# Encoder layer on eight cores: layer norm 0 interleaved with rotary rows and v, and recurrence states on GpSimd

**Profiler page.** One profiled execution on the slowest core, in us unless ns is written; L12 is line 12 of the kernel. 1 busy time (PEld: TensorE's weight loads), 2 busy tenths in 40 slices (PEclk: granted clock), 3 DMA queues, 4 the chain that ended last, 5 costly groups with the idle time before them and its releaser, 6 DMA issues.

```text
span 2983.3 us, 39658 instructions; the slowest of 8 cores (2968.5 to 2983.3 us)
## 1 busy us (share of the span) xinstructions
PE 2322.0 (78%) x12119; PEld 1853.2 (62%) x12119; DVE 1439.4 (48%) x2554; ACT 927.2 (31%) x1634; POOL 347.6 (12%) x630
## 2 busy tenths in 40 slices
PE   1168999887777869999537888899888899888720
PEld 1155444445677748879427777778777777777510
DVE  3443777753555534336541444444444444444455
ACT  2214777764566654443101111111111111111012
POOL 0000000000000000000002222222222222222100
PEclk9999999978777679999659999999999999999855
DMA  4111000001000022311528999999999999999501
GB/s 125 57 51 22 22 12 15 5 1 69 8 22 22 22 99 72 108 43 79 190 106 275 338 337 332 340 339 338 337 337 338 336 337 336 338 336 338 193 35 78
DMA packets 101874, 505.89 MB, mean 170 GB/s; under 512 B 13205, under 2 KB 14122, under 8 KB 66986
## 3 DMA queue, kind: packets, MB, share of 16 engines
q0 software_dynamic: 87840, 459.68, 48.2%
q1 hardware_dynamic: 13834, 43.68, 4.4%
HBM read 484.44 MB, written 16.78 MB: 168 GB/s over the span
## 4 chain that ended last, share of the span: by engine, by line
PE 56%; DMA 15%; DVE 13%; issue 8%; ACT 6%; DVEq 1%; POOL 1%; ACTq 0%; PEld 0%; PEldq 0%; SPq 0%; POOLq 0%
PE psum L1564 10%; DMA SR<-w_gate_up 10%; PE psum L305 8%; PE psum L1590 6%; DMA RB<-w_gate_up 4%; PE psum L404 4%; PE psum L1037 4%; DVE acc L1685 3%; PE psum L391 3%; PE psum L377 3%; PE psum L1577 3%; PE psum L229 2%; PE psum L1540 2%; DVE FA L172 1%; PE psum L1551 1%
## 5 line engine op out<-in xcount | busy, mean ns | idle before, releaser
L1564 PE MATMUL psum<-RB,SR 128*128 128x256 f32 x3280 | 454.1, 293 | 55.7 <-DMA SR<-w_gate_up 54.4
L1564 PEld LDWEIGHTS psum<-RB,SR 128*128 128x128 f32 x3280 | 428.0, 199 | 90.9 <-issue 85.2
L1671 DVE TENSOR_TENSOR RB<-sgt,psum 128x256 fp32r<-128x256 f32 x256 | 107.7, 421 | 656.3 <-ACT sgt L1627 641.4
L1627 ACT ACTIVATE sgt<-psum 128x256 f32<-128x256 f32 x256 | 98.5, 385 | 891.0 <-PE psum L1564 886.5
L1685 DVE TENSOR_TENSOR acc<-acc,psum 128x512 f32<-128x512 f32 x512 | 328.7, 680 | 29.3 <-PE psum L1590 29.1
L1590 PE MATMUL psum<-RB 128*128 128x512 f32 x1024 | 300.1, 417 | 36.6 <-DVE RB L1678 36.4
L502 ACT ACTIVATE SR<-psum 128x1024 fp32r<-128x1024 f32 x256 | 259.6, 1026 | 112.5 <-PE psum L391 95.2
L305 PE MATMUL psum<-RA,SR 128*128 128x512 f32 x896 | 244.0, 431 | 17.1 <-DMA SR<-w_hg 7.2
L1590 PEld LDWEIGHTS psum<-RB 128*128 128x128 f32 x1024 | 186.5, 201 | 75.2 <-issue 50.1
L1577 PE MATMUL psum<-SR,RB 128*128 128x512 f32 x820 | 222.3, 393 | 0.5 <-DVE RB L1671 0.5
L305 PEld LDWEIGHTS psum<-RA,SR 128*128 128x128 f32 x896 | 186.5, 212 | 57.8 <-issue 18.3
(11 more groups left out here) (265 smaller groups left out, 3417.5 us busy)
## 6 DMA issues: line engine op xcount, KB each, us to landing
SR<-w_gate_up POOLq DMA_DIRECT2D x205, 1024.0 KB
SR<-w_down POOLq DMA_DIRECT2D x205, 512.0 KB
RB<-w_gate_up POOLq DMA_DIRECT2D x51, 1024.0 KB
RB<-w_down POOLq DMA_DIRECT2D x51, 512.0 KB
FA<-x SPq DMA_DIRECT2D x16, 512.0 KB, 3.5
SR<-w_hg POOLq DMA_DIRECT2D x16, 512.0 KB, 3.9
kvw<-w_kv POOLq DMA_DIRECT2D x16, 512.0 KB, 3.7
h<-wos SPq DMA_DIRECT2D x16, 512.0 KB, 2.6
```

The source lines that it names most:

```text
L1564: ins = pe.matmul(ps[4 + f % 2][:, h * 256:(h + 1) * 256], wgu_b[i][:, h, j, :], xs3[ex % 2][:, j, :], start=j == 0, stop=j == 7)
```

**Old kernel.**

| what | value |
|---|---|
| time, 3 runs | 2992.58 us median (2987.7 to 3097.82) |
| the profiled execution's own time | 2984.82 us |
| span of its slowest core (of the cores) | 2983.3 us (2968.5 to 2983.3) |
| granted TensorE clock of the cores | 0.886 to 0.893 |
| busy share of the span | PE 78%, DVE 48%, ACT 31%, POOL 12% |
| 0 to 110 us | PE 17.47 us busy, DVE 45.50, ACT 25.55, granted clock 1.00 |
| 110 to 190 us | PE 24.73 us busy, DVE 37.48, ACT 16.29, granted clock 1.00 |
| 190 to 280 us | PE 82.65 us busy, DVE 29.79, ACT 21.11, granted clock 0.94 |
| 900 to 1000 us (recurrence) | PE 79.72 us busy, DVE 57.63, ACT 62.50, granted clock 0.74 |

**Computes.**

```python
h = layer_norm(x, emb_ln_g, emb_ln_b)                     # "layer norm 0"
u = jnp.einsum('bld,dc->blc', h, w_in[l])
hq, hi, hgt, hff, hfb, dq, dk, dv = jnp.split(u, IN_OFFSETS, axis=-1)
hg_out = hgrn2_group(hq, hi, hgt, hff, hfb, ...)          # gated recurrence, forward and backward
da_out = diff_attention_group(dq, dk, dv, lam, ...)       # partial rotary on dq and dk, v = dv
mix = jnp.einsum('blc,cd->bld', jnp.concatenate([hg_out, da_out], axis=-1), w_mix_out[l])
h = layer_norm(DEEPNORM_ALPHA * h + mix, ln1_g[l], ln1_b[l])
h = layer_norm(DEEPNORM_ALPHA * h + memory_cross_attention(h, mem, ...), ln2_g[l], ln2_b[l])
h = layer_norm(DEEPNORM_ALPHA * h + expert_choice_moe(h, ...), ln3_g[l], ln3_b[l])

def layer_norm(x, g, b):
    mu = jnp.mean(xf, axis=-1, keepdims=True)
    var = jnp.mean(jnp.square(xf - mu), axis=-1, keepdims=True)
    return (xf - mu) * lax.rsqrt(var + LN_EPS) * g + b
```

**Modification.** Layer norm 0, the rotary rows and v become one pipeline of turns. In turn t VectorE makes the statistics of chunk t, and ScalarE normalizes it in place; TensorE transposes chunk t-1, multiplies v of chunk t-3, and makes one of 16 pieces of the rotary rows from turn 6 on. Scale and shift of the layer norm are applied per partition in the copies out of PSUM, four instructions of 128x128 on each of ScalarE and VectorE in place of one of 128x512. x has five slots instead of two. The small parameters are loaded after chunk 4, transposed into one bank in turn 3, and worked out at the end of the pipeline. The attention stage then begins with the first head's projection. In the recurrence the scaled states are made by GpSimd (`states_pool`) and no longer by ScalarE. The functions it calls and leaves as they are:

```diff
@@ -94,6 +94,8 @@
         oab_t = at("oab", 180224 + 20480, [128, 1024])
         zr_t = at("zr", 180224 + 24576, [128, 1024], F32R)
 
+        x0_t = at("x0", 65536 + 4 * 8192, [128, 6144])
+
...
@@ -183,71 +185,135 @@
             act.activation(xb[:, 512:1024], hi, AF.Identity, bias=nmr, scale=rstd).then_inc(s_a, 1)
 
 
-        s_x = [sem("x_loaded0"), sem("x_loaded1")]
-        s_idr = sem("ident_r_loaded")
-        s_l0v, s_l0a, s_l0p = sem("ln0_vector"), sem("ln0_scalar"), sem("ln0_transposed")
-        L0V, L0A = 8, 5
+
+
+        NX = 5
+        x0 = [x0_t[:, 1024 * i:1024 * (i + 1)] for i in range(NX)]
+        s_x = [sem("x_loaded%d" % i) for i in range(NX)]
+        s_lnc = sem("ln_columns_loaded")
+        s_l0v, s_l0r, s_l0n, s_l0x = sem("ln0_statistics"), sem("ln0_rstd"), sem("ln0_shift"), sem("ln0_normalized")
+        s_l0t, s_l0e = sem("ln0_transposed"), sem("ln0_stored")
+        g0c, b0c = lnc[:, 0:8], lnc[:, 8:16]
 
         def ln0_sp(sp):
             sp.dma_start(out=ident, in_=c_ident).then_inc(s_const, 16)
-            sp.dma_start(out=lnc, in_=lnc_d).then_inc(s_lnc, 16)
-            load_ln(sp, 0)
-            for tc in range(16):
-                if tc >= 2:
-                    sp.wait_ge(s_l0p, 2 * (tc - 1))
-                sp.dma_start(out=xt[tc % 2], in_=x_d[tc * 128:(tc + 1) * 128, :]).then_inc(s_x[tc % 2], 16)
-            sp.dma_start(out=ropeC_t[:, :], in_=c_ropeC).then_inc(s_rtab, 16)
-            sp.dma_start(out=ropeS_t[:, :], in_=c_ropeS).then_inc(s_rtab, 16)
+            for t in range(16):
+                if t >= NX:
+                    sp.wait_ge(s_l0t, 2 * (t - NX) + 2)
+                sp.dma_start(out=x0[t % NX], in_=x_d[t * 128:(t + 1) * 128, :]).then_inc(s_x[t % NX], 16)
+                if t == 1:
+                    sp.dma_start(out=lnc, in_=lnc_d).then_inc(s_lnc, 16)
+                if t == 4:
+                    prm_sp(sp)
+                    sp.dma_start(out=ropeC_t[:, :], in_=c_ropeC).then_inc(s_rtab, 16)
+                    sp.dma_start(out=ropeS_t[:, :], in_=c_ropeS).then_inc(s_rtab, 16)
 
         def ln0_pool(pool):
-            pool.dma_start(out=onesR, in_=c_ones).then_inc(s_ones, 16)
-            pool.dma_start(out=identR, in_=c_ident).then_inc(s_idr, 16)
-            da_prefetch_pool(pool)
-
-        def ln0_dve(dve):
-            for tc in range(16):
-                xb = xt[tc % 2]
-                dve.wait_ge(s_x[tc % 2], 16 * (tc // 2 + 1))
-                if tc:
-                    dve.wait_ge(s_l0a, L0A * (tc - 1) + 4)
-                ln_stats_dve(dve, xb[:, 0:512], xb[:, 512:1024], s_l0v, L0V * tc, s_l0a, L0A * tc)
-                if tc == 0:
-                    dve.wait_ge(s_lnp, 32)
-                ln_affine_dve(dve, xb, xb, s_l0v, L0V * tc, s_l0a, L0A * tc)
-                dve.wait_ge(s_l0p, 2 * tc + 2)
-                dve.tensor_copy(hT[:, 4:8, tc * 128:(tc + 1) * 128], ps4(7)).then_inc(s_l0v, 1)
-
-        def ln0_act(act):
-            for tc in range(16):
-                xb = xt[tc % 2]
-                ln_act(act, xb[:, 0:512], xb[:, 512:1024], xb, s_l0v, L0V * tc, s_l0a, L0A * tc)
-                act.wait_ge(s_l0p, 2 * tc + 1)
-                act.copy(hT[:, 0:4, tc * 128:(tc + 1) * 128], ps4(6)).then_inc(s_l0a, 1)
+            pool.dma_start(out=Rb(8192, 4096), in_=w_dv_d).then_inc(s_dvw, 16)
+            for i in range(4):
+                pool.dma_start(out=Rb(4096 + i * 1024, 1024), in_=w_rot_d[i]).then_inc(s_rotw, 16)
+            pool.dma_start(out=onesR, in_=c_ones).then_inc(s_zsel, 16)
+            pool.dma_start(out=identR, in_=c_ident).then_inc(s_zsel, 16)
+            pool.dma_start(out=zsel_t[:, :], in_=c_zsel).then_inc(s_zsel, 16)
 
         def transpose4(pe, bank, src, b):
             for a in range(4):
                 ins = pe.transpose(ps4(bank)[:, a, :], src[:, (4 * b + a) * 128:(4 * b + a + 1) * 128], ident)
             return ins
 
+        def rot_pe(pe, i):
+            r, x = divmod(i, 2)
+            tb, w = divmod(r, 2)
+            if i == 0:
+                pe.wait_ge(s_rotw, 64)
+                pe.wait_ge(s_prv, 3)
+            if r >= 2:
+                pe.wait_ge(s_rope, 3 * (r - 2) + 2)
+            pe.wait_ge(s_l0e, 8 * (tb + 1))
+            projB(pe, wrot[2 * w + x], tb, 2 * (r % 2) + x).then_inc(s_rpj, 1)
+
         def ln0_pe(pe):
             pe.wait_ge(s_const, 16)
-            pe.wait_ge(s_ones, 16)
-            for tc in range(16):
-                pe.wait_ge(s_l0v, L0V * tc + 7)
-                if tc:
-                    pe.wait_ge(s_l0a, L0A * tc)
-                transpose4(pe, 6, xt[tc % 2], 0).then_inc(s_l0p, 1)
-                if tc:
-                    pe.wait_ge(s_l0v, L0V * tc)
-                transpose4(pe, 7, xt[tc % 2], 1).then_inc(s_l0p, 1)
+            for t in range(1, 22):
+                if t <= 16:
+                    c = t - 1
+                    pe.wait_ge(s_l0x, c + 1)
+                    if c:
+                        pe.wait_ge(s_l0e, 2 * c)
+                    for b in range(2):
+                        transpose4(pe, 6 + b, x0[c % NX], b).then_inc(s_l0t, 1)
+                if t == 3:
+                    prm_pe(pe)
+                if 3 <= t < 19:
+                    c = t - 3
+                    if c == 0:
+                        pe.wait_ge(s_dvw, 16)
+                    pe.wait_ge(s_l0e, 2 * (c + 1))
+                    if c >= 2:
+                        pe.wait_ge((s_vsa, s_vsv)[c % 2], c // 2)
+                    for j in range(8):
+                        ins = pe.matmul(ps[4 + c % 2], hT[:, j, c * 128:(c + 1) * 128], wdv[:, j, :], start=j == 0, stop=j == 7)
+                    ins.then_inc(s_vpj, 1)
+                if t >= 6:
+                    rot_pe(pe, t - 6)
+
+        def ln0_act(act):
+            for t in range(20):
+                if t < 16:
+                    rstd_act(act, t, s_l0v, s_l0r)
+                if 2 <= t < 18:
+                    c = t - 2
+                    act.wait_ge(s_l0t, 2 * c + 1)
+                    if c == 0:
+                        act.wait_ge(s_lnc, 16)
+                    for j in range(4):
+                        ins = act.activation(hT[:, j, c * 128:(c + 1) * 128], ps4(6)[:, j, :], AF.Identity, bias=b0c[:, j:j + 1], scale=g0c[:, j:j + 1])
+                    ins.then_inc(s_l0e, 1)
+                if t < 16:
+                    xb = x0[t % NX]
+                    xhat_act(act, t, xb[:, 0:512], xb[:, 512:1024], xb, s_l0n, s_l0x)
+                if t >= 4 and t % 2 == 0:
+                    act.wait_ge(s_vpj, t - 3)
+                    act.copy(VTM[:, t - 4, :], ps[4]).then_inc(s_vsa, 1)
+
+        def ln0_dve(dve):
+            dve.memset(epsc, 128.0 * RMS_EPS)
+            dve.memset(nla, -math.log(ALPHA))
+            for t in range(24):
+                if t < 16:
+                    xb = x0[t % NX]
+                    dve.wait_ge(s_x[t % NX], 16 * (t // NX + 1))
+                    if t >= 2:
+                        dve.wait_ge(s_l0x, t - 1)
+                    stats_dve(dve, t, xb[:, 0:512], xb[:, 512:1024], s_l0v, LN_EPS)
+                if 2 <= t < 18:
+                    c = t - 2
+                    dve.wait_ge(s_l0t, 2 * c + 2)
+                    if c == 0:
+                        dve.wait_ge(s_lnc, 16)
+                    for j in range(4, 8):
+                        ins = dve.tensor_scalar(hT[:, j, c * 128:(c + 1) * 128], ps4(7)[:, j - 4, :], g0c[:, j:j + 1], b0c[:, j:j + 1], ALU.mult, ALU.add)
+                    ins.then_inc(s_l0e, 1)
+                if t < 16:
+                    shift_dve(dve, t, s_l0r, s_l0n)
+                if t == 3:
+                    prm_copy_dve(dve)
+                if 5 <= t < 20 and t % 2:
+                    dve.wait_ge(s_vpj, t - 3)
+                    dve.tensor_copy(VTM[:, t - 4, :], ps[5]).then_inc(s_vsv, 1)
+                if t >= 8 and t % 2 == 0:
+                    if t == 8:
+                        dve.wait_ge(s_rtab, 32)
+                    rope_dve(dve, (t - 8) // 2)
+            prm_dve(dve)
 
 
         s_prm = sem("params_loaded")
         s_prp, s_prv, s_pra = sem("params_transposed"), sem("params_vector"), sem("params_scalar")
-        lbt = FA[0:16, 4096:4224]
-        gt = FA[0:4, 4224:4352]
-        sg1 = FA[0:1, 4352:4480]
-        lmb = Fb(4480, 256).rearrange("p (a b) -> p a b", b=64)
+        lbt = x0_t[0:16, 5120:5248]
+        gt = x0_t[0:4, 5248:5376]
+        sg1 = x0_t[0:1, 5376:5504]
+        lmb = x0_t[:, 5504:5760].rearrange("p (a b) -> p a b", b=64)
 
         def prm_sp(sp):
             sp.dma_start(out=lbt, in_=lb_d).then_inc(s_prm, 16)
@@ -258,46 +324,47 @@
 
         def prm_pe(pe):
             pe.wait_ge(s_prm, 112)
-            pe.transpose(ps[0][:, 0:16], lbt, ident_t[0:16, 0:16]).then_inc(s_prp, 1)
-            pe.transpose(ps[1][:, 0:4], gt, ident_t[0:4, 0:4]).then_inc(s_prp, 1)
-            pe.transpose(ps[2][:, 0:1], sg1, ident_t[0:1, 0:1]).then_inc(s_prp, 1)
```

(156 more changed lines are left out.)

15 lines of the change are left out of this document (3 added, 12 removed).

**Predicted.** The prediction took layer norm 0 to be bound by latency, one chain per chunk, not by an engine. It summed 2992.6 - 117 - 3 + 5 = 2878 us and expected 2877, range 2850 to 2908.

**After the run.** Faster: a run takes 3.9% less time than it did.

The changed kernel takes 2872.36 us (median of 4 runs, 2866.47 to 2877.34), the kernel before 2990.14 us beside it: a ratio of 0.9614, 95% interval 0.9579 to 0.9649. One of the 4 runs of the kernel before took 3097.82 us, and such disturbed runs, of the experiments too, are left out of ratios and stage times; without it the median before is 2987.7 us and the fall 115.3 us.

What follows compares the result with a forecast made beforehand.

Steps and rivals of the forecast that it cites:

- Cost of a full turn: Layer norm 0 pipeline: TensorE 4.9 us, VectorE 4.9, ScalarE about 4 per full turn; called 5.3 us with semaphores.
- the forecast's durations: Layer norm 0 pipeline: VectorE's copies 1.4 us a turn, a transpose 0.13 us once TensorE is busy, against 0.24.
- six light turns: Start of layer norm 0: first x lands and starts at 16 us, then six light turns of 4.2 us.
- saving of 117 us: Before the first head's projection: it starts near 122 us instead of 240, minus 117 us, all on the path.
- the 53 forecast: Middle of the layer norm 0 pipeline: ten full turns take 53 us.
- TensorE's last six turns: End of the layer norm 0 pipeline: six last turns take 17 us.
- The last rotary row and the parameters: End of the layer norm 0 pipeline, after the last turns: 7 us, ending at 118 us.
- the uncovered query and key weights: Before the first projection: these weights are asked for with nothing to cover them, 4 us more.
- minus 3 us: Recurrence: the states leaving ScalarE (30.2 us for 94) should give little, minus 3 us.
- TensorE's waits for the turned k: Recurrence: TensorE waits 20.8 us for ScalarE's copy, where ScalarE itself came late from a TensorE piece.
- the forecast's way to a slower kernel: Recurrence: GpSimd's four rounded states take over 3.5 us more in each of 32 turns, about 3000 us; slower 0.01.
- a lower clock in the recurrence: Recurrence, where TensorE is the limit: a denser start may bring the granted clock down earlier, plus 5 us.

**Why the prediction was right: chunks out of one chain, and the terms that missed.**

**The main cause.** Layer norm 0 had been one chain per chunk, in which TensorE stood idle 103.2 of 130 us. With chunks in turns and five slots for x, the engines work on different chunks at once, and a turn costs 5.42 us where a chunk of the chain had cost 9.96. The time to the first attention projection fell from 238.6 to 126.8 us, 112 of the 114 us that the stages sum to; the kernel went from 2990.14 to 2872.36 us, a ratio of 0.9614. Three kernels split it (first projection at). Scale and shift in the copies out of PSUM, alone: 199.9 us (-38.7). Turns and five slots added, rotary rows and v still behind the barrier: 149.6 us (-50.3). Rotary rows and v moved into the turns: 126.8 us (-22.8). The overlap of chunks is the largest of the three, 45% of the gain; with what could be moved into the turns it is 65%.

**Cost of a full turn.** The forecast summed TensorE's and VectorE's work to 4.9 us each and took 5.3 us with semaphores. Measured: 10.83 us for two turns, 5.42 each. The size is right, the make-up is not quite: TensorE works some 4.6 us a turn and waits 1.59 us in every second one. The two turns are one loop over three engines, from a rotary piece through VectorE's rotary row and next statistics and ScalarE's rstd and copies to the next transposes. So 0.8 us of waiting a turn stands where the forecast had 0.4, and less work beside it. Whether another order of VectorE's work within the turn would open this loop was not run. The rows for the forecast's durations came from layer norm 1, a stage in which the same instructions already ran with TensorE busy: VectorE's four copies 17.8 us for 52 (1.37 us a chunk, 1.4 forecast), the eight transposes 1.06 us (1.05 forecast) and not the 1.94 us that eight took in the stage that was being changed.

**The start: two errors that cancelled.** The forecast let the first chunk start at 16 us, as before, and gave six light turns 4.2 us each, so the full turns began at 41. In fact the first statistics began at 7.25 us, since the 1 MB of layer norm parameters no longer stood ahead of x. But the light turns, some of which waited for x among 4 MB of weights and 2 MB of rotary tables, took 6.0 us each: on the slowest core the statistics of chunk 6 began at 43.2 us. That the two errors nearly cancelled is luck. Asking for the rotary tables later brought the projection only 2.4 us forward; the order of the 4 MB of weights was not tested.

**The end: 5 us short.** The forecast put the first projection at 122 us, the median core had it at 126.8. (Its saving of 117 us is 240 minus 122, which makes 118.) On the slowest core it came at 128.5, 6.3 us behind the 122.2 that the forecast's terms add up to, and they split like this. The full turns began 2.0 us late, and the ten of them took 2.1 us more than the 53 forecast: VectorE's last statistics began at 92.9 us, and a turn of 5.4 us ends near 98.3. TensorE's last six turns took 17.4 us, as forecast (17), but they began only at 101.5, since TensorE's turn runs 3.2 us behind VectorE's at its end. This lag is the term that the forecast lacked. The last rotary row and the parameters took 5.5 us (7 forecast), the uncovered query and key weights 4.1 us (4 forecast, from no row). Asking for these weights earlier brought the projection 3.8 us forward.

**The states on GpSimd.** The forecast counted minus 3 us; the recurrence went from 404.4 to 399.6 us, and with the states alone put back on ScalarE it was 404.1 us. So they are worth 4.5 us. The forecast was right that the 29 us of TensorE's waits for the turned k in 200 us would stay. GpSimd needs 603 ns (median) for what took ScalarE 392, without holding up the other engines so: the forecast's way to a slower kernel, 3.5 us more a turn through GpSimd, did not come.

**The granted clock.** The forecast added 5 us for a lower clock in the recurrence after a denser start. This step has no support. In the recurrence the clock is the same; core 0 of the kernel after, 100 us of it (window; its length; busy us of PE, PEld, DVE, ACT, POOL; granted clock; DMA share; GB/s):

```profile
790.00:890.00 100.00, 79.85 (x401) 71.38 (x399) 62.78 (x119) 55.86 (x91) 35.73 (x52) 0.74 0.08 22
```

0.74 is what the kernel before shows from 900 to 1000 us. The attention stage took 3.2 us more (450.6 to 453.8), with a lower clock on some cores: on the slowest one 0.78 in its first 111 us, against 0.89 on the same core before. But the kernel with only the copies changed, whose start is as sparse as before, had 456.0 us there, and the changed kernel with the rotary tables asked for later, whose start is as dense as after, had 450.9. Whether the denser start has a part in the 3.2 us stays open.

**The sum.** 111.8 + 4.8 + 1.3 - 3.2 - 1.1 = 113.6 us by stages. The forecast had 117 + 3 - 5 = 115 for the whole. It came so close because a shortfall of 5.2 us before the projection stands against 1.8 us more in the recurrence and a clock cost of 5 us, of which at most 3.2 showed. That these nearly cancel is luck.

The Trainium skill, Perfetto Trace Analysis, section Optimization Strategy, says that where the most-contended engine changes over a kernel, "performance may be improved by interleaving those regimes in addition to optimizing within each regime". The runs agree that both pay: 89 us came from within layer norm 0, 22.8 us from interleaving it with the rotary rows and v.

**What to carry to other kernels.**

When a stage is one dependent chain per tile, cost the pipelined version by its busiest engine, with durations from a stage in which TensorE is already busy. Then look for a loop that runs through several engines and costs more (0.8 us of waiting in a turn of 5.42 here), and add at the end the time by which the last engine runs behind the first (3.2 us here). Work that is moved into idle slots is not free: 60.5 us of it here gave 22.8 us, since it lengthened the turns and some of it still ran behind the last chunk. And trace every slot's loop through the program order of all engines before saying how many slots are needed: two slots, which a count of one slot's own occupants (9 to 11.3 us, against 10.8 for two turns) had left as perhaps enough, cost 54.1 us.
